# Spreading two sets of inverse roots over the partitions: single fp32 matmuls against ones times split diagonals

### Which function is being tuned?

```python
D_MODEL, SEQ, MEM_LEN, EPS = 1024, 512, 256, 1e-6

def rmsnorm(x, g):
    xf = x.astype(jnp.float32)
    y = xf * lax.rsqrt(jnp.mean(xf * xf, axis=-1, keepdims=True) + EPS)
    return (y * g.astype(jnp.float32)).astype(x.dtype)

# mixer_block:      h = rmsnorm(x, g_mix);   proj = h @ w_in            # 4 tiles of 128 tokens
# cross_attention:  m = rmsnorm(mem, g_m);   k, v = split(m @ w_kv, 2)  # 2 tiles of 128 memory tokens
```

### Which lines change?

For each of the six columns a 128 x 128 diagonal is made of the identity: VectorE writes its fp32r high half, GpSimd makes the product again in float32 and subtracts the high half for the low one. TensorE then multiplies ones (in fp32r) by the high and by the low diagonals, all tiles of a set in one matmul: two matmuls of 512 columns for the tokens, two of 256 for the memory. The token spread moves behind the first tile of the first key panel. VectorE makes the token diagonals behind its split of the first key panel, and the memory diagonals ahead of its copy of the spread token roots. The memory roots are spread once instead of twice. Some semaphores for storing keys and values are merged into one, and ScalarE now waits for both stores where it waited for one.

```diff
@@ -143,7 +143,10 @@
     u_snap = at("u_snap", 144, [2, S])
     memt = at("memt", 192, [MT, D])
     xt = at("xt", 144, [TT, D])
-    rstd_m = at("rstd_m", 200, [2 * M])
+    rstd_m = at("rstd_m", 200, [M])
+    diag_h = at("diag_h", 176, [TT + MT, P], F32R)
+    diag_l = at("diag_l", 179, [TT + MT, P], F32R)
+    spare = at("spare", 182, [2, P])
 
     vg = at("vg", 192, [TT, BW])
     svh = at("svh", 176, [TT, BW], F32R)
@@ -473,8 +478,21 @@
 
             pool.wait_ge(var_ready, 1)
             rsqrt(small(XR, TT), small(XV, TT), TT).then_inc(rstd_ready, 1)
+            pool.wait_ge(rstd_ready, 1)
+
+            def diagonal_low(at, first, tiles):
+
+                for t in range(tiles):
+                    part = spare[:, t % 2, :]
+                    chain(nc.gpsimd.tensor_tensor(part, ident[:], small(first + t).to_broadcast([P, P]), ALU.mult))
+                    pool.wait_ge(diag_hi, at + t + 1)
+                    nc.gpsimd.tensor_tensor(diag_l[:, at + t, :], part, diag_h[:, at + t, :].bitcast(F32), ALU.subtract).then_inc(diag_lo, 1)
+
+            diagonal_low(0, XR, TT)
             pool.wait_ge(var_ready, 2)
             rsqrt(small(RM, MT), small(VM, MT), MT).then_inc(rstd_ready, 1)
+            pool.wait_ge(rstd_ready, 2)
+            diagonal_low(TT, RM, MT)
 
             made = [0]
 
@@ -610,6 +628,7 @@
             act.dma_start(cols[:], cols_in).then_inc(cols_here, 16)
             act.wait_ge(const_ready, 2)
             copy(hd[:, 0:1], cst[:])
+            copy(ones_r[:], ones[:])
             def mem_hi(k):
                 copy(memh[:, k, :], mem_raw(k), scale=pack[:, k:k + 1]).then_inc(memh_ready, 1)
 
@@ -658,7 +677,7 @@
             h_hi(0)
             h_hi(1)
             act.wait_ge(spread_done, 2)
-            copy(rstd_m[:], bank[3]).then_inc(spread_m_read, 1)
+            copy(rstd_m[:], bank[3][:, 0:M]).then_inc(spread_m_read, 1)
             split_hi_halves(K0 + 2)
             h_hi(2)
             h_hi(3)
@@ -1238,8 +1257,15 @@
             dve.wait_ge(squares_ready, TT)
             V.tensor_scalar(small(XV, TT), small(XS, TT), 1.0 / D, EPS, ALU.mult, ALU.add).then_inc(var_ready, 1)
             split_lo_halves(K0)
+            def diagonal_high(at, first, tiles, ready):
+                dve.wait_ge(rstd_ready, ready)
+                for t in range(tiles):
+                    V.tensor_scalar(diag_h[:, at + t, :], ident[:], small(first + t), None, ALU.mult).then_inc(diag_hi, 1)
+
+            diagonal_high(0, XR, TT, 1)
             dve.wait_ge(squares_ready, TT + MT)
             V.tensor_scalar(small(VM, MT), small(MS, MT), 1.0 / D, EPS, ALU.mult, ALU.add).then_inc(var_ready, 1)
+            diagonal_high(TT, RM, MT, 2)
             dve.wait_ge(spread_done, 1)
             V.tensor_copy(rstd_x[:], bank[2]).then_inc(rstd_x_kept, 1)
             split_lo_halves(K0 + 1)
@@ -1248,7 +1274,7 @@
                 dve.wait_ge(panel_done, K0 + n + 1)
                 dve.wait_ge(spread_m_read, 1)
                 V.tensor_tensor(keys[:, 2 * n:2 * n + 2, :], bank[n][:].rearrange("p (t m) -> p t m", t=2),
-                                rstd_m[:].rearrange("p (t m) -> p t m", t=2), ALU.mult).then_inc(k_scaled, 1)
+                                rstd_m[:].unsqueeze(1).to_broadcast([P, 2, M]), ALU.mult).then_inc(k_scaled, 1)
 
             def x_scale(k):
                 dve.wait_ge(x_here[k // 4], 16)
@@ -1996,9 +2022,13 @@
                 nc.tensor.matmul(bank[0][:, 0:P], ones[:], ones[:], start=True, stop=True)
             v_half(0)
             v_half(1)
-            pe.wait_ge(const_ready, 3)
-            pe.wait_ge(rstd_ready, 1)
-            spread(bank[2], XR, TT).then_inc(spread_done, 1)
+            def spread_diagonals(dst, at, tiles):
+
+                pe.wait_ge(diag_lo, at + tiles)
+                for part in (diag_h, diag_l):
+                    ins = nc.tensor.matmul(dst, ones_r[:], part[:, at:at + tiles, :].rearrange("p t m -> p (t m)"),
+                                           start=part is diag_h, stop=part is diag_l)
+                return ins
 
             for n in range(4):
                 for t in range(2):
@@ -2013,11 +2043,11 @@
                             pe.wait_ge(spread_m_read, 1)
                         ins = fm_tile(bank[n][:, t * M:(t + 1) * M], (K0 + n) % SLOTS, t, lambda k: memh[:, k, :],
                                       lambda k: meml[:, k, :], ks=ks)
+                    if n == 0 and t == 0:
+                        spread_diagonals(bank[2][:], 0, TT).then_inc(spread_done, 1)
                 ins.then_inc(panel_done, 1)
                 if n == 0:
-                    pe.wait_ge(rstd_ready, 2)
-                    spread(bank[3][:, 0:M], RM, MT)
-                    spread(bank[3][:, M:2 * M], RM, MT).then_inc(spread_done, 1)
+                    spread_diagonals(bank[3][:, 0:M], TT, MT).then_inc(spread_done, 1)
 
 
             def value_product(b, wide, low, halves, tokens_of, start=False, done=None):
```

More of the change, by code:

```diff
@@ L211, in build @@
     hd = at("hd", 206.5, [PAD])
+    ones_r = at("ones_r", 206.75, [P], F32R)
     RM = 0
@@ L243, in build @@
         rstd_x_kept = sem("rstd_x_kept")
-        kv_back, x_back = sem("kv_back"), sem("x_back")
+        x_back = sem("x_back")
         sums_formed, gth_ready, gtl_ready = sem("sums_formed"), sem("gth_ready"), sem("gtl_ready")
@@ L270, in build @@
         memh_ready, meml_ready = sem("memh_ready"), sem("meml_ready")
+        diag_hi, diag_lo = sem("diag_hi"), sem("diag_lo")
         squares_ready, var_ready, rstd_ready = sem("squares_ready"), sem("var_ready"), sem("rstd_ready")
@@ L280, in build @@
         value_part, value_held, value_out = sem("value_part"), sem("value_held"), sem("value_out")
-        keys_stored, values_stored = sem("keys_stored"), sem("values_stored")
+        kv_moved = sem("kv_moved")
         kv_hi, kv_lo = sem("kv_hi"), sem("kv_lo")
@@ L403, in _ @@
             sp.wait_ge(v_scaled, 4)
-            sp.dma_start(kv_store[1], values[:].rearrange("p a b -> p (a b)")).then_inc(values_stored, 16)
+            sp.dma_start(kv_store[1], values[:].rearrange("p a b -> p (a b)")).then_inc(kv_moved, 16)
             sp.wait_ge(k_scaled, 4)
-            sp.dma_start(kv_store[0], keys[:].rearrange("p a b -> p (a b)")).then_inc(keys_stored, 16)
+            sp.dma_start(kv_store[0], keys[:].rearrange("p a b -> p (a b)")).then_inc(kv_moved, 16)
             sp.wait_ge(lo_ready, GC[0] + 1)
@@ L732, in _ @@
             split_hi_halves(A22)
-            act.wait_ge(keys_stored, 16)
+            act.wait_ge(kv_moved, 32)
             for m in range(2):
@@ L925, in _ @@
             act.dma_start(X[:], x_in).then_inc(x_back, 16)
-            act.dma_start(keys_again[:].rearrange("p a b -> p (a b)"), kv_store[0]).then_inc(kv_back, 16)
-            act.dma_start(values[:].rearrange("p a b -> p (a b)"), kv_store[1]).then_inc(kv_back, 16)
+            act.dma_start(keys_again[:].rearrange("p a b -> p (a b)"), kv_store[0]).then_inc(kv_moved, 16)
+            act.dma_start(values[:].rearrange("p a b -> p (a b)"), kv_store[1]).then_inc(kv_moved, 16)
             for i in range(4, 8):
@@ L968, in _ @@
             split_hi(Q0 + 1)
-            act.wait_ge(kv_back, 32)
+            act.wait_ge(kv_moved, 64)
             copy(kh[:], keys_again[:]).then_inc(kv_hi, 1)
@@ L1347, in _ @@
             halves_lo(wl[:, 0, :], raw[:, 1, :], wh[:, 0, :], sums_hi, 2, sums_lo)
-            dve.wait_ge(values_stored, 16)
+            dve.wait_ge(kv_moved, 32)
             t_lo(1, 2, 3)
```

### What did one profiled run look like?

The page is one execution under the profiler, slowest core; times in us unless marked ns, Lnnn a source line. Parts: engine busy times, 40 slices in busy tenths (PEclk is TensorE's granted clock), DMA queues, the critical chain, the costliest instruction groups (busy, mean ns, idle before and its releaser), DMA issues.

```text
span 871.9 us, 13632 instructions
## 1 busy us (share of the span) xinstructions
PE 863.8 (99%) x5348; PEld 780.4 (90%) x5348; DVE 674.2 (77%) x849; ACT 443.3 (51%) x671; POOL 93.9 (11%) x104
## 2 busy tenths in 40 slices
PE   9999999999999999999999999999999999999997
PEld 7998889999999999988888888899999999988885
DVE  6689879998677679655656475998888888789977
ACT  6765544665453444522444342555544555467555
POOL 0111111111112110024200063000000000000001
PEclk9999999999999999999999999999999999999999
DMA  9978879788999992642222022223223332367622
GB/s 346 404 269 270 209 167 284 245 248 227 306 245 249 261 219 76 250 185 97 71 75 85 13 97 96 97 80 114 96 96 101 124 112 84 139 217 236 195 95 97
DMA packets 29183, 149.90 MB, mean 172 GB/s; under 512 B 3072, under 2 KB 3200, under 8 KB 17408
## 3 DMA queue, kind: packets, MB, share of 16 engines
q1 hardware_dynamic: 19312, 108.67, 34.8%
q0 software_dynamic: 8944, 35.65, 18.0%
q10 hardware_dynamic: 880, 4.92, 1.5%
HBM read 145.04 MB, written 38.27 MB: 210 GB/s over the span
## 4 chain that ended last, share of the span: by engine, by line
PE 93%; DVE 3%; ACT 1%; DMA 1%; issue 1%; POOL 0%; SPq 0%; POOLq 0%; DVEq 0%; ACTq 0%
PE psum L1914 30%; PE psum L1915 30%; PE psum L1916 30%; DMA pack<-first 1%; ACT blk L574 1%; PE psum L1948 0%; PE psum L2346 0%; PE psum L2219 0%; DVE blk L1195 0%; DVE psum L1856 0%; DVE fol L1195 0%; PE psum L1961 0%; PE psum L1964 0%; PE psum L1967 0%; DVE outb L1901 0%
## 5 line engine op out<-in xcount | busy, mean ns | idle before, releaser
L1914 PE MATMUL psum<-th,w7h 128*128 128x256 f32 x504 | 142.8, 283 | 0.0
L1916 PE MATMUL psum<-th,w7l 128*128 128x256 f32 x504 | 142.6, 283 | 0.0
L1915 PE MATMUL psum<-tl,w7h 128*128 128x256 f32 x504 | 142.6, 283 | 0.0
L1195 DVE TENSOR_TENSOR wl<-raw,wh 128x2048 fp32r<-128x2048 f32 (+1 forms) x40 | 75.7, 1910 | 34.7 <-ACT wh L574 34.7
L1914 PEld LDWEIGHTS psum<-th,w7h 128*128 128x128 f32 x504 | 96.7, 192 | 0.1
L1915 PEld LDWEIGHTS psum<-tl,w7h 128*128 128x128 f32 x504 | 96.7, 192 | 0.0
L1916 PEld LDWEIGHTS psum<-th,w7l 128*128 128x128 f32 x504 | 96.7, 192 | 0.0
L1914 PE MATMUL psum<-gth,blk 128*128 128x256 f32 x256 | 72.6, 283 | 0.2 <-ACT gsnap L574 0.2
L1915 PE MATMUL psum<-gtl,blk 128*128 128x256 f32 x256 | 72.4, 283 | 0.0
L574 ACT ACTIVATE wh<-raw 128x2048 fp32r<-128x2048 f32 (+1 forms) x40 | 61.9, 1567 | 20.2 <-PE psum L1916 13.2
L574 ACT ACTIVATE blk<-raw 128x1024 fp32r<-128x1024 f32 (+1 forms) x38 | 46.4, 1235 | 48.4 <-PE psum L1916 25.9
(11 more groups left out here) (321 smaller groups left out, 2386.4 us busy)
## 6 DMA issues: line engine op xcount, KB each, us to landing
raw<-weights SPq DMA_DIRECT2D x60, 1024.0 KB, 4.8
fo_sums<-fo POOLq DMA_DIRECT2D x10, 1024.0 KB, 7.1
fo_sums<-fo POOLq DMA_DIRECT2D x10, 768.0 KB, 10.9
sums<-w_sums SPq DMA_DIRECT2D x5, 1024.0 KB, 6.5
fo_sums<-fo_sums POOLq DMA_DIRECT2D x10, 512.0 KB, 13.9
raw<-fo_sums SPq DMA_DIRECT2D x10, 512.0 KB, 4.7
more<-fo_sums SPq DMA_DIRECT2D x10, 512.0 KB, 4.8
raw<-weights SPq DMA_DIRECT2D x5, 768.0 KB, 5.7
```

What stands on the lines that cost most here:

```text
L1195: return V.tensor_tensor(dst, v, f32(hi), ALU.subtract)
L1914: nc.tensor.matmul(dst, lh, rh, start=start, stop=False, **kw)
L1915: nc.tensor.matmul(dst, lh, rl, start=False, stop=False, **kw)
L1916: return nc.tensor.matmul(dst, ll, rh, start=False, stop=stop, **kw)
```

### How long did it take before?

| what | value |
|---|---|
| time, median of 3 runs | 873.75 us (873.53 to 874.3) |
| profiled execution, time / span | 873.69 us / 871.9 us |
| granted TensorE clock, mean | 0.998 |
| TensorE matmuls busy | 863.8 us (99%) |
| VectorE, ScalarE, GpSimd busy | 674.2 (77%), 443.3 (51%), 93.9 us (11%) |

### What happened to the run time?

The kernel needs nearly the same time, 0.16% more.

The changed kernel takes 875.42 us (median; 874.65 to 876.17), the kernel before 873.89 us in the same rounds (873.53 to 874.68), 17 runs each. The ratio is 1.0016, 95% interval [1.0009, 1.0022]: slower by 0.8 to 1.9 us, and the medians differ by 1.53 us. The profiled execution took 875.02 us with a span of 873.3 us; the one before had 871.9 us.

The account below looks back on a forecast made before the run. TensorE, busy 99% of the span, was taken as the bound. Saving 0.9 to 1.1 us against a wait of some 1.5 us for GpSimd's low diagonals gave 0.5 us net loss: 874.2 us, range 872.7 to 876.9.

Parts of the forecast that it names:

- TensorE is the bound and passes a loss on one for one: TensorE, busy for 99% of the span, also between 29 and 42 us, should pass gains or losses there to the end.
- A wait for GpSimd would eat up the gain: At the token spread behind the first key tile, TensorE arrives at 32.0 us, GpSimd's last low diagonal at 33.6 to 33.7.
- The net loss of about 0.5 us: Over the whole change: a wait of some 1.5 us against 0.9 to 1.1 us saved, so 0.5 us lost net.
- the likeliest case: Whole kernel: time within 0.2% of the kernel before, chance 0.68; slower by over 0.2% had 0.28, faster 0.04.
- The wait was put at some 1.5 us: TensorE behind the first key tile waits for four low diagonals from GpSimd, about 1.0 us a tile.
- The saving was put at 0.9 to 1.1 us: Cheaper spread matmuls on TensorE save 0.36 and 0.57 us, and perhaps 0.08 us twice behind the bursts.
- The forecast's way to the other side: GpSimd needs only 0.3 us an operation, TensorE hardly waits, time 873.0 us; faster by over 0.2% had chance 0.04.
- The memory spread is no new wait: At the memory spread, the diagonals are ready at 36.4 us and TensorE gets there at 37.
- VectorE's lateness stays under its slack: Second key panel's split some 2.5 us later than 32.40, first half ready by 36.6; later splits keep under a microsecond of slack.

### Why was the prediction right, and what it mis-sized?

**The main cause.** Between the first and the second tile of the first key panel TensorE now stands still until GpSimd has written the fourth low diagonal: it could go on at 32.03 us and goes on at 33.80, a loss of 1.77 us. The cheaper matmuls give back only 0.71 us. The stretch from the end of the value panels to the first token matmul of 512 columns takes 25.93 us instead of 24.80, and the time rises from 873.89 to 875.42 us. When VectorE made the low diagonals instead of GpSimd, the wait fell to 0.49 us, the stretch to 24.33 us, and the time to 873.46 us against 873.93 before, the same within noise.

**The sum of the stretch after the change.** Wait 1.77; token spread 0.57 instead of 0.89, so -0.32; memory spread 0.50 instead of 0.89, so -0.39; one gap of 0.08 at the third key panel. Together +1.14 us, and +1.13 us are measured. Each old burst is counted at 0.89 us: 0.81 us, and 0.08 us by which the second matmul behind it came late. The 0.50 us of the memory spread hold a wait of 0.16 us.

**TensorE is the bound and passes a loss on one for one: right.** TensorE is busy 99% of both spans, and behind the stretch every profile takes 818.05 to 818.21 us to the end. With GpSimd's token products made twice the wait was 3.23 us, the stretch 2.45 us longer than in the changed kernel, and the time 877.71 us, 2.3 us above it; 1.46 us of this was wait and 1.3 us a lower clock of TensorE behind it.

**A wait for GpSimd would eat up the gain, and the kernel would end slightly slower: right in kind and in sign.** GpSimd's operations were priced at 0.36 and 0.50 us and took 0.40 and 0.46 us; the last token diagonal was expected at 33.6 to 33.7 us and came at 33.75. That the moment fits so well is in part luck. The first subtraction began at 30.50 us instead of 30.05: VectorE's split of the first key panel, with a product of GpSimd beside it, took 2.57 instead of 2.36 us, and VectorE's first high diagonal came behind it. The seven operations then took 3.25 us where the forecast's prices make 3.56.

**The net loss of about 0.5 us: mis-sized, it was 1.13 us.** The forecast was 874.2 us in a range of 872.7 to 876.9; 875.42 lies inside, and the change stays within 0.2% as the likeliest case had it, but nearer to its slow edge. Two terms of the sum failed:

- The wait was put at some 1.5 us and was 1.77. The forecast's own times, 32.0 and 33.6 to 33.7, already gave 1.6 to 1.7, and the sum rounded them down.
- The saving was put at 0.9 to 1.1 us and was 0.71. A pair of 512 columns was priced at twice the 0.23 us of a steady run of matmuls. The first one after a wait took 0.34 us to the next, so the pair cost 0.57. Where TensorE did not have to wait, the memory pair cost the forecast 0.24 us; in the changed kernel it cost 0.50.

The forecast's way to the other side was mis-summed too. At 0.3 us an operation its own working puts the last low diagonal at 30.05 + 7 x 0.3 + 6 x 0.08 = 32.6 us, a wait of 0.6 us and not hardly any, and the time near 873.4 us and not 873.0.

**"The memory spread is no new wait": wrong.** Its low diagonals were expected at 36.4 us and came at 37.35, since GpSimd's last subtraction took 1.33 us instead of 0.46 beside VectorE's split of the second key panel. TensorE could have gone on at 37.25 and did at 37.41; that and the slower restart make the pair 0.26 us dearer than it was without the wait. The Trainium skill, "SBUF — State Buffer", section "Who interferes with whom", says that a VectorE instruction with two inputs in SBUF contends with a GpSimd instruction that reads SBUF. The trace agrees: 1.34 and 1.33 us for 0.40 and 0.46 us of work, and the splits beside them at 2.57 and 2.73 us instead of 2.36. Both had begun while a split was running; the product that began at 35.54 us, 0.16 us before one, kept its 0.40 us. With GpSimd's part given to VectorE the splits took 2.36 and 2.35 us.

**VectorE's lateness stays under its slack: nearly.** The second key panel's split moved from 32.40 to 35.70 us, 3.3 us where 2.5 were forecast: the root came at 34.4 us as expected, but VectorE's two diagonals and its copy of the spread roots, 1.25 us from 34.45 on, stand between it and the split. That lateness alone, put into the kernel before by five extra copies on VectorE, made the stretch 0.67 us longer; its time was 874.49 against 873.92 us, not clear of noise. In the changed kernel it stands behind TensorE's own delay, and the one gap left there is 0.08 us. The two losses overlap and must not be added.

**What stays open.** The medians differ by 1.53 us, the stretch explains 1.13 us of it. The interval of the difference (0.8 to 1.9 us) holds both, and the end of the value panels alone moved by 0.5 us over the five profiles; no run here ties the rest to the change. The merged semaphores for keys and values were not tried alone; behind the stretch TensorE has the same two waits before and after, of 0.2 us each.

### What carries over to other kernels?

Replacing a short burst on the bounding engine by cheaper instructions is worth only their difference, here 0.7 to 1.0 us, and any chain that a slower engine must first finish has to end before the bounding engine gets there. Lay the helper's steps on the timeline one by one (here seven operations of 0.4 to 0.5 us each from 30.5 us on) and compare their end with the arrival. If they come late, give the step to an engine that does it faster: VectorE made four low diagonals in 1.13 us, with one instruction each, where GpSimd took 3.25 us. Moving the consumer further back is another way; it was not tried here.

### What did the runs show of the hardware?

- In the profiled executions 3.1 us of idling cost TensorE its clock and 1.6 us did not. With GpSimd's token products made twice, after 3.07 us without a matmul the next ones ran at a granted clock of 0.50 (256 columns each 0.21 us instead of 0.12) until about 2.9 us after the restart, which cost 1.3 us on top of the wait. Four of the five executions of that kernel had a mean clock of 0.996 or 0.997 and took 877.6 to 878.2 us. The fifth had 0.999 and took 876.44 us, close to the changed kernel's 875.42 plus the 1.4 us of added wait, so it seems to have kept its clock. That is not shown, since only a slower one has a trace.
- GpSimd's operations on 128 columns that began during one of VectorE's two-input splits took about three times as long (0.40 to 1.34 us, 0.46 to 1.33 us), and VectorE paid too, 0.2 to 0.4 us for each pair of splits.
- A matmul that follows a wait costs more than its place in a steady run: 0.34 instead of 0.23 us for 512 columns, 0.22 instead of 0.12 us for 256.
